# The first steps of a two-layer encoder kernel: weight strips, single norms and a new order of loads

**Profile.** The page is one execution under the profiler, slowest core; times in us unless marked ns, Lnnn a source line. Parts: engine busy times, 40 slices in busy tenths (PEclk is TensorE's granted clock), DMA queues, the critical chain, the costliest instruction groups (busy, mean ns, idle before and its releaser), DMA issues.

```text
span 850.2 us, 13663 instructions; the slowest of 8 cores (834.7 to 850.2 us)
## 1 busy us (share of the span) xinstructions
PE 621.2 (73%) x3727; PEld 332.7 (39%) x3777; DVE 602.6 (71%) x1184; ACT 547.5 (64%) x836; POOL 447.4 (53%) x419
## 2 busy tenths in 40 slices
PE   0076573675768699999888248679999999899664
PEld 0033231332334355555554023335555555555332
DVE  2678976699998999999876214447756677788643
ACT  3468876698988869797666324536576656675530
POOL 2415756387886777777656200324454554455551
PEclk9998877788799999999998669678888889999967
DMA  9947919163361345434122434864445465653321
GB/s 174 185 110 147 208 56 174 61 187 98 89 160 63 100 152 159 148 92 127 70 105 78 148 105 109 148 103 96 128 108 129 100 128 102 133 106 94 70 62 41
DMA packets 128801, 98.88 MB, mean 116 GB/s; under 512 B 102367, under 2 KB 110327, under 8 KB 128727
## 3 DMA queue, kind: packets, MB, share of 16 engines
q1 hardware_dynamic: 119367, 88.57, 41.9%
q0 software_dynamic: 9360, 9.44, 8.0%
HBM read 64.80 MB, written 18.19 MB: 98 GB/s over the span
## 4 chain that ended last, share of the span: by engine, by line
PE 32%; issue 17%; ACT 16%; DVE 13%; DMA 12%; POOL 6%; SPq 3%; DVEq 0%; ACTq 0%; POOLq 0%
PE P L432 10%; PE P L439 7%; DMA XNT<-XNK 5%; PE PW L540 4%; PE XP L512 4%; DVE TI L929 4%; PE PS L412 2%; DVE TI L950 2%; DMA X<-x1d 2%; DMA QNT<-QN 2%; ACT TI L699 2%; ACT PE L646 2%; ACT LA L720 2%; ACT A L727 2%; POOL TI L1092 2%
## 5 line engine op out<-in xcount | busy, mean ns | idle before, releaser
L1050 POOL TENSOR_TENSOR PTT<-PE,EAB 128x1024 bf16<-128x1024 f32 x68 | 145.2, 2136 | 153.0 <-ACT PE L646 152.9
L929 DVE SCALAR_TENSOR_TENSOR TI<-XP,PVT,TI 128x384 f32<-128x384 f32 (+1 forms) x264 | 153.1, 596 | 41.8 <-ACT TI L699 40.1
L512 PE MATMUL XP<-XNT,WinX 128*128 128x387 bf16 (+1 forms) x704 | 147.5, 360 | 48.3 <-DMA XNT<-XNK 42.9
L432 PE MATMUL P<-WinB,X1T 128*128 128x512 bf16 x526 | 141.6, 418 | 4.8 <-DVE X L851 2.9
L646 ACT ACTIVATE PE<-PS,MNEG 128x1024 f32<-128x1024 f32 x68 | 75.3, 1107 | 95.4 <-PE PS L412 94.4
L512 PEld LDWEIGHTS XP<-XNT,WinX 128*128 128x128 bf16 x704 | 75.2, 108 | 109.4 <-issue 74.9
L1092 POOL TENSOR_TENSOR TI<-A,TI 128x384 f32<-128x384 f32 (+1 forms) x88 | 98.2, 1115 | 30.6 <-ACT A L727 30.4
L950 DVE TENSOR_TENSOR_SCAN TI<-LA,HC,TI 128x384 f32<-128x384 f32 (+1 forms) x88 | 90.7, 1030 | 11.0 <-POOL TI L1092 10.9
L1082 POOL TENSOR_TENSOR A<-LA 128x384 f32<-128x384 f32 (+1 forms) x88 | 97.2, 1105 | 0.0
L540 PE MATMUL PW<-WoutA,HG 128*128 128x512 bf16 (+1 forms) x273 | 69.5, 399 | 29.3 <-POOL HG L1075 21.0
L553 PE MATMUL GR<-XCb,WG 128*128 128x384 bf16 (+1 forms) x176 | 48.6, 362 | 57.9 <-ACT LA L720 40.6
(11 more groups left out here) (127 smaller groups left out, 1062.1 us busy)
## 6 DMA issues: line engine op xcount, KB each, us to landing
XS<-xt SPq DMA_DIRECT2D x32, 512.0 KB, 3.9
x1d<-XR SPq DMA_DIRECT2D x18, 512.0 KB, 2.7
X<-x1d SPq DMA_DIRECT2D x18, 512.0 KB, 5.0
XR<-xt SPq DMA_DIRECT2D x17, 512.0 KB, 3.7
BST<-w_in_b SPq DMA_DIRECT2D x16, 512.0 KB, 4.9
yp<-X SPq DMA_DIRECT2D x16, 512.0 KB, 2.7
WinX<-w_in_a POOLq DMA_DIRECT2D x4, 512.0 KB, 28.6
WinG<-w_in_a POOLq DMA_DIRECT2D x1, 2048.0 KB, 16.9
```

The lines of the kernel that those rows point to most:

```text
L432: ins = e.matmul(P[:, half * 512:(half + 1) * 512], v3(X1T[f % 3])[:, kc, :], WinB[:, kc, c0 + half * 512:c0 + (half + 1) * 512], start=(k ...
L512: ins = e.matmul(XP[s % NXP][:, 0:n + 3], WinX[:, kc, c * 128:(c + 1) * 128], XNT[k % 2][:, kc, X0 - 3:X0 + n], start=(kc == 0), stop=(kc ...
L929: e.scalar_tensor_tensor(TI[:, s % NTI, 0:n], XP[s % NXP][:, t:t + n], PVT[:, 8 * t + c:8 * t + c + 1], TI[:, s % NTI, 0:n], ALU.mult, ALU ...
L1050: e.tensor_tensor(PTT[st % 2][:, :].rearrange("p (b j q) -> p b j q", b=2, j=4), PX[st % 2][:, :].rearrange("p (b j q) -> p b j q", b=2, j=4),
```

**Old kernel.**

- time, median of 3: 847.78 us (844.13 to 850.66)
- the profiled execution's own time: 851.22 us
- its span, slowest core: 850.2 us (cores: 834.7 to 850.2)
- busy, PE / DVE / ACT / POOL: 73% / 71% / 64% / 53%
- TensorE waiting for turned x tiles (XNT) at L512, in all: 42.9 us
- WinX in 4 loads of 512 KB (written), issue to landing: 28.6 us median
- WinG in 1 load of 2048 KB (written): 16.9 us
- WoutA in 1 load of 2048 KB (written): 18.1 us
- DISTM, issue to landing: 14.6 us

**Computes.**

```python
def a_layer(x, conv_hist, h0, norm_g, w_in, conv_w, conv_b, wa, ba, wx, bx, lam, w_out):
    u = rms_norm(x, norm_g) @ w_in                 # 1024 -> 2048
    xb, gate = u[..., :D_RNN], u[..., D_RNN:]
    xc, conv_new = causal_conv(xb, conv_hist, conv_w, conv_b)      # 4 taps
    h, h_last = rglru(xc, h0, wa, ba, wx, bx, lam) # 4 blocks of 256, gates, scan over time
    y = (h * jax.nn.silu(gate)) @ w_out
    return x + y, conv_new, h_last
```

**Modification.** The weights w_in_a and the two gate weights are laid out on the host so that a 128-column strip (a 256-channel block of both gates) is contiguous, and each strip has its own load and semaphore. GpSimd issues four of them at once and the others after the third x tile has landed. WinG comes in eight strips at steps 12 to 26, WoutA in eight at steps 28 to 42, instead of one load each at steps 8 and 20. The three x tiles of block 0 get a root and a reciprocal each. The gain is loaded as one row and broadcast by two matmuls with a row of ones into GP; GAIN is copied from GP in step 1. Squares, root, norms, turns and x loads of blocks 1 and 2 have new steps. The exponentials of EAB move from before step 0 to steps 4 to 11, in place, and the masking products to steps 9 to 15. ScalarE waits for the decay constants at its first gate, not before step 0.

```diff
+SSQ_AT, ROOT_AT, NORM_AT, TURN_AT, XSL_AT = {}, {}, {}, {}, {}
+for _k in range(1, NBLK):
+    _r = {1: 3, 2: 10}.get(_k, 8 * (_k - 1))
+    _n = 1 if _k < 3 else 2
+    ROOT_AT[_r] = _k
+    for _i in range(3):
+        SSQ_AT[_r - 2 + _i] = 3 * _k + _i
+        NORM_AT[_r + _n + _i] = 3 * _k + _i
+        TURN_AT[_r + (_n if _k < 3 else 4) + _i] = 3 * _k + _i
+        if _k + 1 < NBLK:
+            XSL_AT[_r + (_n if _k < 3 else 3) + _i] = 3 * (_k + 1) + _i
...
         load_xs(0)
-        e.dma_start(out=GAIN[:, :], in_=anorm.partition_broadcast(128)).then_inc(s_gain, 16)
+        e.dma_start(out=GROW[:, :], in_=anorm.unsqueeze(0)).then_inc(s_gain, 16)
         load_xs(1)
         load_xs(2)
         e.dma_start(out=PVR[:120, :], in_=pvec).then_inc(s_pv, 16)
         e.dma_start(out=IDF[:, :], in_=ident).then_inc(s_pv, 16)
-        e.dma_start(out=DISTM[:, :], in_=distm).then_inc(s_dist, 16)
         turn_x(0)
         load_xs(3)
         turn_x(1)
         load_xs(4)
         turn_x(2)
         load_xs(5)
+        e.dma_start(out=DISTM[:, :], in_=distm).then_inc(s_dist, 16)
...
-            if 3 <= c <= 5 and k + 2 < NBLK:
-                load_xs(3 * (k + 2) + c - 3)
-            if 4 <= c <= 6 and k + 1 < NBLK:
-                turn_x(3 * (k + 1) + c - 4)
+            if s in XSL_AT:
+                load_xs(XSL_AT[s])
+            if s in TURN_AT:
+                turn_x(TURN_AT[s])
...
     def pe():
         e = nc.tensor
+        e.wait_ge(s_one, 1)
+        e.wait_ge(s_gain, 16)
+        e.matmul(GP[:, 0:512], ONE[0:1, :], GROW[0:1, 0:512], start=True, stop=True)
+        e.matmul(GP[:, 512:D], ONE[0:1, :], GROW[0:1, 512:D], start=True, stop=True).then_inc(s_gp, 1)
...
+        def decay(h):
+            slope = float(2.0 ** (-8.0 * (h + 1) / N_HEADS))
+            ins = e.activation(EAB[:, :, h, :], DISTM[:, 0:256].rearrange("p (a q) -> p a q", a=2), AF.Exp, scale=-slope)
+            if h % 8 == 7:
+                ins.then_inc(s_eab, 1)
+
         e.wait_ge(s_dset, 4)
-        ssq(0)
-        ssq(1)
-        ssq(2)
-        root3(0)
-        e.wait_ge(s_gain, 16)
-        e.activation(GP[:, 0:512], GAIN[:, 0:512], AF.Copy)
-        e.activation(GP[:, 512:D], GAIN[:, 512:D], AF.Copy).then_inc(s_gp, 1)
+        for q in range(3):
+            ssq(q)
+            root1(q)
         e.activation(SMALL[:, 8:16], SMALL[:, 0:8], AF.Exp, scale=-1.0)._wait_ge(s_lam, 1).then_inc(s_laexp, 1)
-        e.wait_ge(s_dist, 16)
-        for q in range(2):
-            for h8 in range(2):
-                g = 2 * q + h8
-                for h in range(8):
-                    slope = float(2.0 ** (-8.0 * (8 * h8 + h + 1) / N_HEADS))
-                    ins = e.activation(v3(ETMP[g])[:, h, :], DISTM[:, 128 * q:128 * q + 128], AF.Exp, scale=-slope)
-                ins.then_inc(s_eab, 1)
-        ssq(3)
-        ssq(4)
-        ssq(5)
-        e.wait_ge(s_prep, 1)
+        e.wait_ge(s_pvt, 1)
...
-            if c >= 6 and k + 2 < NBLK:
-                ssq(3 * (k + 2) + c - 6)
-            if c == 0 and 1 <= k < NBLK - 1:
-                ssq(3 * (k + 1) + 2)
+            if s in SSQ_AT:
+                ssq(SSQ_AT[s])
+            if s == 1:
+                e.wait_ge(s_gp, 1)
+                e.activation(GAIN[:, 0:512], GP[:, 0:512], AF.Copy)
+                e.activation(GAIN[:, 512:D], GP[:, 512:D], AF.Copy).then_inc(s_gaind, 1)
+            if s == 4:
+                e.wait_ge(s_dist, 16)
+                e.wait_ge(s_ss, 6)
+            if 4 <= s < 12:
+                decay(2 * s - 8)
+                decay(2 * s - 7)
...
-        e.wait_ge(s_gain, 16)
-        recip3(0)
         for q in range(3):
+            recip1(q)
             norm(q)
...
-        for p in range(4):
-            e.dma_start(out=WinX[:, :, 256 * p:256 * (p + 1)],
-                        in_=w_in_a[:, 256 * p:256 * (p + 1)].rearrange("(c p) n -> p c n", p=128)).then_inc(s_wx[p], 16)
-            if p == 1:
-                e.dma_start(out=WG[:, 0, :, :], in_=wga.rearrange("(c p) n -> p c n", p=128)).then_inc(s_wg, 16)
-                e.dma_start(out=WG[:, 1, :, :], in_=wgx.rearrange("(c p) n -> p c n", p=128)).then_inc(s_wg, 16)
...
+        load_wx(0)
+        load_wx(1)
+        load_wg(0)
+        load_wx(2)
+        e.wait_ge(s_xsl[2], 16)
+        load_wx(3)
+        load_wg(1)
+        load_wx(4)
+        load_wx(5)
+        load_wg(2)
+        load_wx(6)
+        load_wx(7)
+        load_wg(3)
...
-            if s == 8:
-                e.dma_start(out=WinG[:, :, :], in_=w_in_a[:, D:2 * D].rearrange("(c p) n -> p c n", p=128)).then_inc(s_wgb, 16)
-            if s == 20:
-                e.dma_start(out=WoutA[:, :, :], in_=w_out_a.rearrange("(c p) n -> p c n", p=128)).then_inc(s_wouta, 16)
+            if s in (9, 11, 13, 15):
+                g = (s - 9) // 2
+                q, h8 = divmod(g, 2)
+                e.tensor_tensor(EAB[:, q, 8 * h8:8 * h8 + 8, :], EAB[:, q, 8 * h8:8 * h8 + 8, :],
+                                DISTM[:, 256 + 128 * q:384 + 128 * q].unsqueeze(1).to_broadcast([128, 8, 128]),
+                                ALU.mult)._wait_ge(s_eab, h8 + 1).then_inc(s_eabd, 1)
+            if 12 <= s < 28 and s % 2 == 0:
+                st = (s - 12) // 2
+                e.dma_start(out=WinG[:, st, :, :].rearrange("p c n -> p (c n)"), in_=w_in_a[8 + st]).then_inc(s_wgb[st], 16)
+            if s == 28:
+                e.wait_ge(s_eabd, 4)
+            if 28 <= s < 44 and s % 2 == 0:
+                kc = (s - 28) // 2
+                e.dma_start(out=WoutA[:, kc, :], in_=w_out_a[kc * 128:(kc + 1) * 128, :]).then_inc(s_wouta, 16)
```

More of the change, by code:

```diff
@@ L71, in build @@
     pvec = din("pvec", [120, 128])
-    w_in_a = din("w_in_a", [D, 2 * D]); wga = din("wga", [D, 256]); wgx = din("wgx", [D, 256])
+    w_in_a = din("w_in_a", [16, 128, D]); wg = din("wg", [4, 128, D])
     w_out_a = din("w_out_a", [D, D]); w_kv = din("w_kv", [D, 256])
@@ L101, in build @@
     e0 = ExitStack()
-    ETMP = [sb("ETMP%d" % i, [128, D], st=e0) for i in range(4)]
-    DISTM = sb("DISTM", [128, 512], st=e0)
     IDF = sb("IDF", [128, 128], st=e0)
     PVR = sb("PVR", [128, 128], st=e0)
+    GROW = sb("GROW", [1, D], st=e0)
+    ONE = sb("ONE", [1, 128], st=e0)
     e0.close()
@@ L118, in build @@
     XR = [sb("XR%d" % i, [128, D], st=eA) for i in range(2)]
+    e3 = ExitStack()
+    DISTM = sb("DISTM", [128, 512], st=e3)
+    e3.close()
     WoutA = sb("WoutA", [128, NCH, D], BF16, st=eA)
-    WinX = sb("WinX", [128, NCH, D], BF16, st=eA)
-    WinG = sb("WinG", [128, NCH, D], BF16, st=eA)
-    WG = sb("WG", [128, 2, NCH, 256], BF16, st=eA)
+    WinX = sb("WinX", [128, NCH, NCH, 128], BF16, st=eA)
+    WinG = sb("WinG", [128, NCH, NCH, 128], BF16, st=eA)
+    WG = sb("WG", [128, 4, 2, 2, 256], BF16, st=eA)
     XNT = [sb("XNT%d" % i, [128, NCH, PITCH], BF16, st=eA) for i in range(2)]
@@ L168, in build @@
     s_prep, s_pvt = sem("s_prep"), sem("s_pvt")
-    s_wx = [sem("s_wx%d" % i) for i in range(4)]
-    s_wg, s_wgb, s_gain = sem("s_wg"), sem("s_wgb"), sem("s_gain")
+    s_wx = [sem("s_wx%d" % i) for i in range(NCH)]
+    s_wgb = [sem("s_wgb%d" % i) for i in range(NCH)]
+    s_wg = [sem("s_wg%d" % i) for i in range(4)]
+    s_gain = sem("s_gain")
+    s_one = sem("s_one")
     s_wouta, s_woutb = sem("s_wouta"), sem("s_woutb")
@@ L179, in build @@
     s_ss, s_rt3, s_rs, s_nrm, s_hist = sem("s_ss"), sem("s_rt3"), sem("s_rs"), sem("s_nrm"), sem("s_hist")
-    s_gp, s_x, s_sh, s_tap0, s_cv, s_xcb = sem("s_gp"), sem("s_x"), sem("s_sh"), sem("s_tap0"), sem("s_cv"), sem("s_xcb")
+    s_gp, s_gaind, s_x, s_sh, s_tap0, s_cv, s_xcb = sem("s_gp"), sem("s_gaind"), sem("s_x"), sem("s_sh"), sem("s_tap0"), sem("s_cv"), sem("s_xcb")
     s_r, s_i, s_tr, s_thi, s_ea, s_ti = sem("s_r"), sem("s_i"), sem("s_tr"), sem("s_thi"), sem("s_ea"), sem("s_ti")
@@ L500, in pe @@
                 n = width(k)
-                if k == 0 and c % 2 == 0:
-                    e.wait_ge(s_wx[c // 2], 16)
+                if k == 0:
+                    e.wait_ge(s_wx[c], 16)
                 if c == 0:
@@ L508, in pe @@
                     e.wait_ge(s_cv, 3 * (s - NXP + 1))
-                if s == 0:
-                    e.wait_ge(s_pvt, 1)
                 for kc in range(NCH):
-                    ins = e.matmul(XP[s % NXP][:, 0:n + 3], WinX[:, kc, c * 128:(c + 1) * 128],
+                    ins = e.matmul(XP[s % NXP][:, 0:n + 3], WinX[:, c, kc, :],
                                    XNT[k % 2][:, kc, X0 - 3:X0 + n], start=(kc == 0), stop=(kc == NCH - 1))
@@ L519, in pe @@
                 if j == G0:
-                    e.wait_ge(s_wgb, 16)
                     e.wait_ge(s_nrm, NGP)
+                if kj == FULL0:
+                    e.wait_ge(s_wgb[cj], 16)
                 if j - G0 >= 2:
@@ L524, in pe @@
                 for kc in range(NCH):
-                    ins = e.matmul(PG[j % 2][:, 0:n], WinG[:, kc, cj * 128:(cj + 1) * 128], XNT[kj % 2][:, kc, X0:X0 + n],
```

(75 more changed lines are left out.)

**Forecast.** Bounds: TensorE idle until 42.93 us for block 0's turned x tiles, and a 14.5 us turned-tile wait near 141 us. Terms -9 - 12 + 7 = -14 us gave 834 us, range 821 to 845.

**Outcome.** Slower: a run takes 0.91% more time than it did.

The changed kernel takes 855.45 us (median), the kernel before 847.58 us in the same comparison: ratio 1.0091, 95% interval 1.0068 to 1.0114, so it is slower by 0.9%, about 7.7 us (ratio less one, times 847.6 us; the differences between runs below are worked out likewise). 834 us had been predicted. The profiled execution of after took 856.65 us.

A forecast was written before the change was run, and what follows sets the result against it.

The forecast's parts named there:

- the place of the late roots, norms and turns: Start of the second block: its later root was said to start that block late; no separate size given.
- sum of -9 - 12 + 7: Whole kernel: 9 us off the start, 12 off the wait near 141 us, 7 added for ScalarE; -14 us.
- the other side: Strongest counter-case: ScalarE work costs 10 us, second block starts late, wait near 141 us stays; about 853 us, no separate chance.
- turned tiles at 34 us, 9 us earlier than before: Kernel start: norms per landed tile, gain broadcast off the queue and less competing weight traffic bring block 0's turns 9 us earlier.
- take 12 us out of the wait of 14.5 us near 141 us: TensorE's wait at 141 to 156 us, taken to stand behind WoutA's single load: strips remove most of it, 12 us.
- +7 us for ScalarE: Steps 1 to 11: decay exponentials, three squares and gain copies move from idle time into busy ScalarE; 7 of about 10 us.
- the full ScalarE cost: Counter-case, steps 1 to 11: the added ScalarE work costs its full 10 us.
- a late second block: Counter-case, second block: its later root starts that block late; no separate size given.
- a wait near 141 us that stays: Counter-case, TensorE's 14.5 us wait: it stays because the w_in_b and x loads cause it.

**Why the prediction was wrong.**

The main cause of the measured slowdown of 7.7 us is the new place of the squares, root and norms of blocks 1 and 2. The change puts the roots at steps 3 and 10 instead of 0 and 8, the norms at steps 4 to 6 and 11 to 13 instead of 2 to 4 and 10 to 12, and a turn can go out only behind its norm. The last turn of block 1 is issued 24.3 us after block 0 began (65.8 against 41.5 us, medians of cores), where the kernel before took 18.9 us (64.2 against 45.3), and that of block 2 33.1 us after block 1 began, where it took 26.8. TensorE reaches block 1 before its tiles: the gap ahead of it (from ScalarE's first instruction of the last step to that of the next block's first step; 3 to 4 us where nothing waits) is 11.9 us instead of 3.1, and block 1 takes 35.3 us from its first step to its last instead of 30.8. With nothing but these step tables put back the gap is 3.7 us, block 1 takes 31.5 us and the kernel takes 0.9990 of the time of before, against 1.0091, so 8.6 us hang on them, with an uncertainty of about 3. The gap ahead of block 2 (8.7 us, 4.8 before) is not part of this: it stayed at 7.4 us, and its cause is open.

- The step that failed first was the place of the late roots, norms and turns: the prediction put nothing for it into its sum of -9 - 12 + 7. It stood only in a sentence on the other side, without a price of its own, and the runs have 8.6 us for it. It could be seen in the diff and the profile before: TensorE's first product of block 1 came at 68.7 us, 4.5 us after that block's last turn was issued at 64.2 (medians of cores), and such a turn took 4.26 us to land on the slowest core. So the path had no slack, and a root three steps later had to cost.
- The prediction said: turned tiles at 34 us, 9 us earlier than before, since the turns compete with less weight traffic. That weights on the DMA engines hold the turns was right; that there would be less of them was wrong. TensorE's first product came at 38.7 us instead of 42.5 (medians of cores), and block 0 began 3.8 us earlier. The wait that the change put ahead of its last eight weight loads ends when the third x tile lands, and that tile's turn is issued only after that, so the 4 MB that these loads read stand ahead of it. A turn issued at 18.6 us took 24.93 us to land; with the loads held until the turns were down, one issued at 18.4 us took 6.24 us, and the kernel won 7.9 us. This is a gain that the change missed and no loss against the kernel before.
- It said: strips of 512 KB (as read) every second step take 12 us out of the wait of 14.5 us near 141 us. This step failed most in size. That the turn stood behind the load of WoutA was right: with all strips of WinG and of WoutA issued together again, a gap of 17.8 us came back at the same block. But the strips are as many bytes, and they too go out among the turns, in four blocks instead of one. TensorE's waits for turned tiles between 130 and 240 us fell from 15.9 to 10.1 us (medians of cores), and undoing the spread cost only 1.9 us, inside the noise. With the same strips issued in steps without turns, 5.4 us of those waits were left and the kernel won 6.5 us. I subtracted the wait that I saw and did not charge the new ones, although the diff shows strips at even steps and turns at chunks 4 to 6.
- It said: +7 us for ScalarE, whose decay exponentials, squares and gain copies fall into steps 1 to 11. With the exponentials and the masking left out the kernel won 2.8 us, which is not clear of the noise, so the sign is likely and 7 was too much for this part; squares and gain copies were not measured alone. ScalarE is not as full there as I assumed, since the late block leaves it idle (3.19 us busy from 70 to 80 us on the slowest core, against 9.94 before).
- On the other side the prediction named about 853 us: the full ScalarE cost, a late second block, and a wait near 141 us that stays because of the w_in_b and x loads. The measured 855.45 us is close to that by luck. The late block was right; the wait near 141 us did shrink, from 14.5 to 5.0 us on the slowest core, and came back with the loads in one, so it was not held by the w_in_b and x loads alone.
- Terms by the runs: -3.8 (start) - 1.9 (spread) + 8.6 (tables) + 2.8 (decays) = +5.7 us, beside the measured 7.7. The first is read from the traces and good to some 2 us, the others from runs with one part undone and good to some 3 or 4 each. The last 2 us lie within what these runs can tell apart.

**What to carry to other kernels.**

A load that was cut into strips moves the same bytes: look for where each strip goes out against the transfers with a deadline, and put it into the steps that have none (6.5 us here). A hold on prefetches should end when the urgent transfer has landed, not when its source data has (7.9 us here). But held too long, the prefetches are late themselves: with the turns first and the step tables of before, the kernel took 0.9940 of the time of before, and TensorE waited 7.9 us for strips of WinX. When a diff moves a producer to a later step, price it by the deadline of its consumer, even where the reason for the change lies elsewhere.

**What the runs showed of the hardware.**

- SyncE's issue of the third DMA transpose, a tile of 128 x 1024 bf16, took 10.51 us in the changed kernel with weights in flight (18.63 us, slowest core), and 1.57 us with the eight weight loads held back. The queue's next x load stands behind it: the one for x tile 5 was issued at 29.23 us and at 20.03 us.
- ScalarE's table switches show as 1.28 us each around a root that does not share its table (54.98 and 56.59 us in the chain of waits of the changed kernel). The Trainium skill, "ScalarE: Activation LUTs", section "What ACT_TABLE_LOAD costs", has about 1283 ns for the load; the trace agrees. In the kernel before, the root at step 8 (76.69 us) stands directly behind a square root of the recurrence and has no load of its own; at step 10 it has one. The changed kernel has 51 such loads on each core, the kernel before and the one with the step tables put back have 49.
